# A delta-rule mixer's chunk products in 64x64 tiles, stage by stage over five pairs of chunks

### What does this kernel compute?

```python
def wkv_scan(S0, r, w, k, v, kk, a):
    def step(S, inp):
        r_t, w_t, k_t, v_t, kk_t, a_t = inp
        sa = jnp.einsum('bhij,bhj->bhi', S, -kk_t)
        S = (S * w_t[:, :, None, :] + sa[..., None] * (kk_t * a_t)[:, :, None, :]
             + v_t[..., None] * k_t[:, :, None, :])
        return S, jnp.einsum('bhij,bhj->bhi', S, r_t)
```

### What was edited?

A chunk's 64x64 blocks are computed by themselves, each on its own quarter of the PE array, with the even chunk of a pair on partitions 0 to 63 and the odd one on 64 to 127. Buffers lose the masked half. `ar`, which held zeros so that heads could be told apart by partition halves, is half as large and written by one operation instead of two. Each level is run for all five pairs before the next, with a buffer for each pair; the masks of the levels and the first `xx[:, p, 1]` are made by GpSimd instead of VectorE; the two additions of a level become one operation. The token transposes move behind the levels. In the state chain the two halves of the state have semaphore counts of their own, and the outputs of a chunk are computed inside the chain.

```diff
-        gb = a_(9088, 2, 4, P)
-        gk = a_(10112, 2, 4, P)
-        xx = a_(11136, 4, P)
-        xt = a_(11648, 4, P)
-        mo = a_(12672, 4, P)
+        xx = a_(2176, TT, 2, 4 * 64)
+        mo = a_(7296, TT, 2, 4 * 64)
+        gr = a_(24400, TT, 2, 2, 2, 2, 64)
...
+            def level_t(lv, p):
+                pe.wait_ge(q["mo"], masked(lv, p))
...
+                if p >= 2:
+                    pe.wait_ge(q["te"], level_step(lv, p - 2))
+                for m in range(4):
+                    for e in range(2):
+                        ins = nc.tensor.matmul(PS[half(e), p % 2, 64 * m:64 * m + 64],
+                                               mo[half(e), p, lv % 2, 64 * m:64 * m + 64],
+                                               xx[half(e), p, 0, 64 * m:64 * m + 64], start=True, stop=True)
+                ins.then_inc(q["t"], 1)
+
+            def level_x(lv, p):
+                pe.wait_ge(q["te"], level_step(lv, p))
...
+                for side in range(2):
+                    if side == 0 and lv == 4:
+                        continue
+                    for m in range(4):
+                        for e in range(2):
...
+                            ins = nc.tensor.matmul(PS[half(e), 2 + p, o:o + 64], tm_m if side else xt_m,
+                                                   xt_m if side else tm_m, start=True, stop=True)
+                ins.then_inc(q["x"], 1)
...
+            for lv in range(5):
+                level_t(lv, 0)
+                level_t(lv, 1)
+                if lv:
+                    ada_group_turn(lv - 1)
+                level_t(lv, 2)
+                level_x(lv, 0)
+                level_t(lv, 3)
+                level_x(lv, 1)
+                if lv:
+                    pe.wait_ge(mod_ready, 2 + lv)
+                ada_unit(U_AD3 + 4 * lv, 7, 0)
+                level_t(lv, 4)
+                ada_unit(U_AD3 + 4 * lv + 1, 7, P)
+                level_x(lv, 2)
+                ada_unit(U_AD3 + 4 * lv + 2, 7, 2 * P)
+                level_x(lv, 3)
+                ada_unit(U_AD3 + 4 * lv + 3, 7, 3 * P)
+                level_x(lv, 4)
+            ada_group_turn(4)
...
+            tokens(0)
+            for p in range(TT):
+                news(p)
+                if p:
+                    linear(p - 1)
+                if p + 1 < TT:
+                    tokens(p + 1)
+                solved(p)
+            linear(TT - 1)
...
+            for n in range(9):
+                c = (n - 1) % 9
+                for t in range(2):
+                    if n:
+                        pe.wait_ge(q["st"], 2 * (n - 1) + t + 1)
+                    for g in range(2):
+                        ins = nc.tensor.matmul(PS[half(g), 6 + t, 0:64], et[half(g), c // 2, c % 2, t, :],
+                                               st[half(g), c if c < 8 else 9, t, :], start=True, stop=True)
+                    ins.then_inc(q["st_mm"], 1)
+                outputs(n - 1 if n else 8)
...
+            for lv in range(5):
+                for p in range(TT):
...
+                    nc.scalar.copy(tm[:, p % 4, :], PS[:, p % 2, 0:256]).then_inc(q["te"], 1)
...
+            for p in range(TT):
+                pool.wait_ge(q["gm"], p + 1)
+                ch.link(nc.gpsimd.tensor_tensor(two(xx[:, p, 1, :]), strict(p), each4(c_("first_t")), ALU.mult))
+                nc.gpsimd.tensor_tensor(two(xx[:, p, 1, :]), two(xx[:, p, 1, :]), each4(ident64), ALU.add)\
+                    .then_inc(q["mo"], 1)
+                nc.gpsimd.tensor_tensor(two(mo[:, p, 0, :]), strict(p), each4(c_("levels")[:, 0:64]), ALU.mult)\
+                    .then_inc(q["mo"], 1)
+            for lv in range(1, 5):
+                for p in range(TT):
+                    if lv >= 2:
+                        pool.wait_ge(q["t"], level_step(lv - 2, p))
+                    nc.gpsimd.tensor_tensor(two(mo[:, p, lv % 2, :]), strict(p),
+                                            each4(c_("levels")[:, 64 * lv:64 * lv + 64]), ALU.mult).then_inc(q["mo"], 1)
```

More of the change, by code:

```diff
@@ L71 @@
 _at = 0
-for _name, _n in (("ident", P), ("ones", P), ("blk", P), ("gram", 4 * P), ("first", P), ("first_t", P),
-                  ("levels", 5 * P), ("rot", ROPE), ("cos", T), ("sin", T), ("scan", T), ("before", P),
+for _name, _n in (("ident", P), ("ones", P), ("blk", P), ("ident64", 64), ("gram", 2 * 64), ("first", 64),
+                  ("first_t", 64), ("levels", 5 * 64), ("rot", ROPE), ("cos", T), ("sin", T), ("scan", T), ("before", P),
                   ("falling", 4), ("valid", TT), ("slot0", NE), ("pick", 2)):
@@ L397, in build, with each, half, chunk @@
         cv_done = sem("cv_done")
[L399 to L404, removed]
+        ident64 = c_("ident64")
+        def each(v, n):
+            return v.unsqueeze(1).to_broadcast([P, n, 64])
+        def half(e):
+            return slice(64 * e, 64 * e + 64)
+        def chunk(p, e):
+            return slice(p * P + 64 * e, p * P + 64 * e + 64)
+        def level_step(lv, p):
+            return TT * lv + p + 1
+        def masked(lv, p):
+            return 2 * p + 2 if lv == 0 else 2 * TT + level_step(lv - 1, p)
         def rwkv_in_pe(pe):
@@ L469, in rwkv_pe @@
             ins.then_inc(q["bon_mm"], 1)
-            pe.wait_ge(q["der"], 8)
+            pe.wait_ge(q["der"], 6)
             for p in range(TT):
+                b = 2 * (p % 2)
+                if p >= 2:
+                    pe.wait_ge(q["gm"], p - 1)
+                for j, src in ((0, bf), (1, kf)):
+                    for t in range(2):
+                        for e in range(2):
+                            for g in range(2):
+                                o = 256 * j + 128 * t
+                                ins = nc.tensor.matmul(PS[half(e), b + g, o:o + 128].rearrange("p (k n) -> p k n", k=2),
+                                                       src[half(g), t, chunk(p, e)], ar[half(g), t, :, chunk(p, e)],
+                                                       start=True, stop=True)
+                ins.then_inc(q["gram"], 1)
+                if p >= 2:
+                    pe.wait_ge(q["x0"], p - 1)
+                for t in range(2):
+                    for e in range(2):
+                        for g in range(2):
+                            ins = nc.tensor.matmul(PS[half(e), 4 + b + g, 64 * t:64 * t + 64],
+                                                   ar[half(g), t, 0, chunk(p, e)], bf[half(g), t, chunk(p, e)],
+                                                   start=True, stop=True)
+                ins.then_inc(q["gram"], 1)
@@ new lines, in level_t @@
+            def level_t(lv, p):
+                pe.wait_ge(q["mo"], masked(lv, p))
+                if lv:
+                    pe.wait_ge(q["xe"], level_step(lv - 1, p))
+                else:
+                    pe.wait_ge(q["gm"], TT)
+                    pe.wait_ge(q["x0"], p + 1)
+                if p >= 2:
+                    pe.wait_ge(q["te"], level_step(lv, p - 2))
+                for m in range(4):
+                    for e in range(2):
+                        ins = nc.tensor.matmul(PS[half(e), p % 2, 64 * m:64 * m + 64],
+                                               mo[half(e), p, lv % 2, 64 * m:64 * m + 64],
+                                               xx[half(e), p, 0, 64 * m:64 * m + 64], start=True, stop=True)
+                ins.then_inc(q["t"], 1)
@@ new lines, in level_x @@
+            def level_x(lv, p):
+                pe.wait_ge(q["te"], level_step(lv, p))
+                if lv == 0:
+                    pe.wait_ge(q["x0"], TT)
+                for side in range(2):
+                    if side == 0 and lv == 4:
+                        continue
+                    for m in range(4):
+                        for e in range(2):
+                            xt_m = xx[half(e), p, 1, 64 * m:64 * m + 64]
+                            tm_m = tm[half(e), p % 4, 64 * m:64 * m + 64]
+                            o = 256 * side + 64 * m
+                            ins = nc.tensor.matmul(PS[half(e), 2 + p, o:o + 64], tm_m if side else xt_m,
+                                                   xt_m if side else tm_m, start=True, stop=True)
+                ins.then_inc(q["x"], 1)
@@ new lines, in ada_group_turn @@
+            def ada_group_turn(lv):
+                pe.wait_ge(ada_row, 8 + lv)
+                for j in range(4):
+                    ins = ada_turn(7, 2 * j, ad_row2[:, j * P:(j + 1) * P])
+                ins.then_inc(ada_tp, 1)
+            for lv in range(5):
[7 more added lines that the diff above has]
+                level_x(lv, 1)
+                if lv:
+                    pe.wait_ge(mod_ready, 2 + lv)
[7 more added lines that the diff above has]
+                level_x(lv, 4)
@@ L525, in rwkv_pe @@
[L525 to L540, removed]
-                ins.then_inc(q["wu"], 1)
[L542 to L548, removed]
@@ L549, in rwkv_pe, with tok_h, g_, news @@
-                ins.then_inc(q["lin"], 1)
```

(199 more changed lines are left out.)

195 lines of the change are left out of this document (41 added, 154 removed).

### What does the profiler show before the change?

How to read it: one execution, slowest core, us unless ns; L and a number is a source line. 1 busy time by engine, 2 the same in 40 slices (tenths; PEclk the granted TensorE clock), 3 DMA queues, 4 the chain that set the end, 5 groups by cost and what they waited for, 6 DMA issues and landing times. The chain is left out here.

```text
span 2584.2 us, 29580 instructions
## 1 busy us (share of the span) xinstructions
PE 2100.9 (81%) x12121; PEld 1582.7 (61%) x12121; DVE 879.5 (34%) x1621; ACT 447.8 (17%) x978; POOL 138.9 (5%) x112
## 2 busy tenths in 40 slices
PE   4987888796799994989379778878878999858883
PEld 3765776545699983444158567765457999734431
DVE  1556444214322332111217554542233233321113
ACT  1112110012321221111110211100132212211111
POOL 0010000301000001000100100011100000010001
PEclk9987998897799995999679789988888999869996
DMA  6351111200022223688345311111001222238862
GB/s 252 128 200 34 50 50 35 72 26 1 9 82 82 82 94 123 255 311 321 127 172 205 115 38 62 58 37 46 26 1 32 84 82 80 100 126 323 315 247 104
DMA packets 67401, 296.44 MB, mean 115 GB/s; under 512 B 12208, under 2 KB 13296, under 8 KB 58416
## 3 DMA queue, kind: packets, MB, share of 16 engines
q1 hardware_dynamic: 52480, 255.67, 27.8%
q10 hardware_dynamic: 9776, 20.86, 2.1%
q0 software_dynamic: 4992, 17.83, 1.9%
HBM read 247.97 MB, written 46.35 MB: 114 GB/s over the span
## 5 line engine op out<-in xcount | busy, mean ns | idle before, releaser
L359 PE MATMUL PS<-s_hT,s_ring 128*128 128x272 f32 x1088 | 261.3, 404 | 25.0 <-issue 15.6
L359 PEld LDWEIGHTS PS<-s_hT,s_ring 128*128 128x128 f32 x1088 | 213.3, 197 | 71.2 <-issue 16.1
L1770 PE MATMUL PS<-s_arena 128*128 128x512 f32 x512 | 233.7, 611 | 17.7 <-DMA s_arena<-moe_gu 15.1
L1294 PE MATMUL PS<-s_x_hi,s_w_hi 128*128 128x272 f32 x1024 | 217.7, 294 | 11.7 <-ACT s_w_hi L1272 6.6
L1294 PE MATMUL PS<-s_x_hi,s_w_lo 128*128 128x272 f32 x1024 | 214.0, 291 | 0.0
L1294 PE MATMUL PS<-s_x_lo,s_w_hi 128*128 128x272 f32 x1024 | 213.6, 291 | 0.0
L1770 PEld LDWEIGHTS PS<-s_arena 128*128 128x128 f32 x512 | 97.2, 195 | 135.0 <-issue 132.3
L1281 DVE TENSOR_TENSOR s_w_lo<-s_ring,s_w_hi 128x1024 fp32r<-128x1024 f32 x64 | 78.4, 1225 | 294.6 <-ACT s_w_hi L1272 294.6
L1294 PEld LDWEIGHTS PS<-s_x_hi,s_w_hi 128*128 128x128 f32 x1024 | 164.4, 191 | 13.8 <-issue 6.8
L1294 PEld LDWEIGHTS PS<-s_x_lo,s_w_hi 128*128 128x128 f32 x1024 | 163.6, 192 | 0.0
L1294 PEld LDWEIGHTS PS<-s_x_hi,s_w_lo 128*128 128x128 f32 x1024 | 162.0, 191 | 0.0
(11 more groups left out here) (334 smaller groups left out, 2929.4 us busy)
## 6 DMA issues: line engine op xcount, KB each, us to landing
s_ring<-wstream SPq DMA_DIRECT2D x216, 512.0 KB, 3.6
s_arena<-moe_gu SPq DMA_DIRECT2D x32, 2048.0 KB, 12.2
s_arena<-moe_dn SPq DMA_DIRECT2D x32, 1024.0 KB, 5.8
xs_d<-s_arena SPq DMA_DIRECT2D x32, 512.0 KB, 6.7
s_arena<-xs_d SPq DMA_DIRECT2D x32, 512.0 KB, 7.8
ys_d<-s_arena ACTq DMA_DIRECT2D x32, 512.0 KB, 8.7
s_arena<-qup SPq DMA_DIRECT2D x2, 1152.0 KB, 4.9
s_xT<-x SPq DMA_DIRECT2D x1, 2176.0 KB, 8.4
```

The source lines that it names most:

```text
L359: ins = nc.tensor.matmul(PS[0:rows, 2 * pair + h, 0:HALF], w[:, k, :], hT[:, k, h * HALF:(h + 1) * HALF], start=(k == 0), stop=(k == DT - 1))
L1294: ins = nc.tensor.matmul(PS[:, 2 * pair + h, 0:HALF], w[:, j % 2, k, :], v[:, k, h * HALF:(h + 1) * HALF], start=(k == 0 and n == 0), stop ...
L1770: ins = nc.tensor.matmul(PS[:, 2 + e % 2, :], xeT[e % 2][:, k, :], gu_w[e % 2][:, k, :], start=(k == 0), stop=(k == DT - 1))
```

### What were the times without the change?

| what | before |
|---|---|
| median of three runs | 2587.63 us (2585.57 to 2589.95) |
| the profiled execution, its own time | 2586.04 us |
| span of its trace | 2584.2 us |
| TensorE matmuls busy | 2100.9 us (81%), 12,121 records |
| VectorE busy | 879.5 us (34%), 1,621 operations |
| ScalarE busy | 447.8 us (17%), 978 operations |
| GpSimd busy | 138.9 us (5%), 112 operations |
| mean granted TensorE clock | 0.879 of full speed |

### What did the forecast say?

TensorE was taken to bound the changed stretch. Per layer, 130 us for 201, 8 less in the state chain and 1 ahead save 80; both layers 160: 2587.6 - 160 = 2428 us, range 2380 to 2482.

### Did it help?

Run time went down by 9.6%.

The changed kernel takes 2340.23 us (median of four runs, 2335.5 to 2343.31) where the kernel before, in its runs beside it, took 2588.79. The ratio is 0.9038, with a 95% interval of 0.9018 to 0.9058: 248 us less. The forecast was 2428 us with a range of 2380 to 2482; the kernel is faster than the lower end of that range.

A forecast was written before the change was run, and what follows sets the result against it.

The forecast's parts named there:

- the stage up to the chain of states: Each layer's Gram, level, value and linear products ahead of the state chain: 130 us for 201.
- the chain with its outputs: State chain in each layer: 1.4 us a step for 1.93, outputs behind it vanish, 8 us less.
- A 64x64 record moves half as many columns, but needs its load too: 0.05 us: Price of each of 2,000 small TensorE records per layer, from loads 0.05 us apart: 100 us.
- 0.64 us for sixteen: Earlier kernel's sixteen records alternating between four column groups, read as 0.04 us each.
- the 100 of the forecast: Stage ahead of the state chain: 2,000 records of 64x64 at 0.05 us, 100 us.
- with 8 forecast: Bubbles where the stages meet (first masks, first token copies, last eviction): about 8 us.
- the weight units: Weight units in the stage ahead of the state chain, 320 records: add 13 us.
- the 9 us of turns and transposes: 40 turns and 40 transposes in the stage ahead of the state chain: add 9 us.
- The forecast's own case of 0.04 us a record: Small TensorE records at 0.04 us instead of 0.05: the kernel ends near 2388 us.
- The rival of the forecast: Tiles don't overlap, 2,000 records keep 0.14 us each, stage 280 + 30 us: 2788 us; chance of slower 0.05.

### Why the prediction missed: records that overlap, and a clock that stays up

The forecast was 2428 us, a saving of 160; measured were 2340.23 and 248. Its direction was right, and so was the stage that it put the gain in. Two terms of its sum were off, and by the figures of layer one they make up 86 of the 88 us: the stage up to the chain of states, forecast at 130 us in each layer, took 93.4 (36.6 less), and the chain with its outputs, forecast to save 8, saved 14.5. The 8 was also added up too low: steps of 1.4 us for 1.93 and no outputs behind them (5.6 us before the change) come to some 10.

**The main cause of the measured outcome** is that TensorE now works through the levels without a stop, on small products that run beside each other in different quarters of the array. In layer one TensorE was busy for 172.2 us of that stage before and for 85.8 after, and stood still for 29.1 before and 7.6 after. Two things make this, the overlap and the five pairs in turn, and either of them alone keeps most of the gain. With the levels run pair by pair again, the tiles left as they are, the kernel took 2406.93 us. With the five pairs left in turn, but the matmuls of each quarter issued together instead of alternating, it took 2381.88. With both undone it took 2535.56, and its stage up to the chain took 197.5 us in layer one, where the kernel before took 201.3 and the changed kernel 93.4 (in layer two 185.1, 201.6 and 94.7). At full clock a level of one pair then took 3.84 us, as much as before the change. So products on a quarter of the array, with evictions of half the width, gave little in that stage as long as they neither overlapped nor had another pair's work to fill the waits. That was the real surprise: 195 of the 248 us go when only the order of instructions is changed.

The 195 us are 86 more than the two edits cost one by one, and the clock is what the trace shows for it. The levels ran at a granted clock of 0.97 in the changed kernel, 1.00 with the matmuls reordered, 0.90 pair by pair, and 0.56 with both. With both, the first levels ran at 1.00 and started 3.84 us apart; from 258.1 us to the end of the levels the clock was at its lower level, 1.2 GHz, and they started 5.9 apart, in the same order. That is some 39 us in the levels of layer one and, by the same working (129.3 for some 98), 31 in those of layer two. The products behind the levels took 43.7 and 39.6 us in the two layers, for 35.5 and 35.5 at full clock, which is another 12. So the clock is worth about 82 us in that run, an estimate, which is the size of the 86 (the pair-by-pair run lost some to the clock too, within its 67). Waits of 0.9 us in each level left it at 0.90, and single-quarter work alone left it at 1.00; why the two together take it down stays open.

**The step that failed** is "A 64x64 record moves half as many columns, but needs its load too: 0.05 us". It took the spacing of loads in a product that moved 128 columns, 0.42 us for eight of them in turn in two column halves, as the price of a record that moves 64, because such a record still needs its load. The load added next to nothing. In these traces the price goes with the columns moved, and is shared between the quarters that take turns: inside a run of one quarter, records that move 128 columns start 0.110 us apart and records that move 64 start 0.058 apart. Once under way, records of 64x64 weights that move 128 columns in two quarters in turn start 0.055 apart, as those eight did with loads of 128 rows; with 64 columns they start 0.029 apart. The timeline of the changed kernel has both kinds:

```profile
304.32 1.09 PE L602 MATMUL PS<-s_arena 64*64 64x128 f32 x16
305.25 0.63 PE L589 MATMUL PS<-s_arena 64*64 64x64 f32 x16
```

The last record of each product alone lasts 0.27 and 0.22 us, so the other fifteen starts fill 0.82 and 0.41. Dividing the whole time of a product by its records, as the forecast did with 0.64 us for sixteen, counts that last record in: those sixteen started 0.027 apart, not 0.04. With the ends of the products, a record of 64 columns came every 0.032 us where two quarters take turns, and every 0.0145 where four do; only where eight records in a row stayed in one quarter did it come to 0.044 to 0.052. By the count of records (1,360 at 0.032, 320 at 0.0145, 240 Gram records in about 6 us, 80 of 128 columns in about 4) that is some 58 us for the 100 of the forecast. The other terms held: TensorE idled 7.6 us in the stage, with 8 forecast, and the weight units took 0.6 us each (13 us forecast for twenty, 12 taken). With the 9 us of turns and transposes this makes 87 of the 93.4 us; part of the other 6 went to the lower clock at the start of the stage (0.50 up to 227 us, 0.61 from 236.6 to 241). The forecast's own case of 0.04 us a record, 2388, was still too high.

The Trainium skill, "TensorEngine Tiling (Array Packing)", Tiling Modes, Key Properties, says that different tiles can load weights and multiply in parallel. By that rule a record's own load is no floor on the pace, as the forecast had made it. The trace agrees, with 0.0145 us between starts where the records inside one quarter's run were 0.058 apart.

**The chain of states** was forecast at 1.4 us a step and took 0.72, where it took 1.93 before. A step now has eight short records and two VectorE operations of 0.28 us that overlap with the other half's. How much the smaller products gave and how much the halves that take turns wasn't separated; the clock gave little of it. Before the change the chain ran at a granted clock of 0.50, with TensorE busy for 10.6 of its 15.6 us and for 3.4 of the 5.2 ahead of it; after the change it ran at 1.00, with TensorE busy for 6.4 of 6.7 us and for 23 of the 26 ahead of it. With the outputs put behind the chain, the clock fell near its end, and a step then took 0.87 us instead of 0.72, still far from the 1.93 at the same lower level. The outputs gain more by it. Behind the chain they took 2.5 us in each layer at half clock; inside it they fit in its gaps.

**The rival of the forecast**, tiles that don't overlap and a kernel that ends at 2788 us, took a price of 0.14 us a record, that of full-size records with twice the columns. No record of 64 columns came near it: with no overlap within a run and at the lower clock, a record took 0.09 (1.41 us for sixteen loads). But its thought was right in part: without overlap and without other work in the waits, nearly all of the stage's gain was gone.

### What carries over to other kernels?

When products are cut to quarters of the array, their order decides what they cost: let each matmul go to another quarter than the one before, to all four if the data allows, and keep independent work between a product and its eviction. Price a small record by the spacing of starts where quarters alternate as they will in the new code, by the columns that it moves, and don't add its load to it. Judging each half by what its removal costs can mislead: here one undone cost 42 us, the other 67, and both 195.

### What did the runs show of the hardware?

- Records of 64x64 weights and 64 columns of 32-bit floats came every 0.0145 us with four quarters in turn, and every 0.032 with two (0.029 between starts inside a product). Runs of four records in one quarter cost next to nothing (0.015 over four quarters), runs of eight did (0.044 to 0.052 over two, 0.058 inside a run). How long a run may be before it costs was measured at these two lengths only.
- With the quarters in runs, matmul records started out of the program's order where one run met the next: three of the last product of `linear` started at 308.82, 308.93 and 308.98 us, among the last three of the product ahead of it (308.87, 308.93 and 308.99).
- With 128 columns moved, starts were 0.111 us apart on the whole array, 0.055 with two column halves of 128 rows in turn, and 0.055 with two quarters of 64 rows in turn.
- Records of 128 columns in four quarters: 32 loads in 0.86 us at full clock in the Gram products, 0.027 each; with eight in a row in one quarter they started 0.110 apart inside a run, and 160 took 14.4 us in all, part of them at the lower clock.
- GpSimd takes 0.73 us for a product of 128x256 with 32-bit floats where both operands lie in SBUF; VectorE needed 0.69 for 128x512.
- The granted clock was 0.56 in levels with TensorE busy for 117 of 137.4 us and the small products in runs of one quarter, and 0.90 in levels with it busy for 65 of 85.7 us and the quarters in turn.
